# Sliding attention run as one pipeline over its four blocks, with a branch projection in split terms

## The edit

- `wa` is split like every other unit and multiplied in three terms; the transposed output is kept as two parts, `OATh` and `OATl`, written by ScalarE (high) and VectorE (low) instead of half each as one copy.
- The attention's output `OBT` is put where the queries `QT2` were, and `GT` where `OBT` was.
- The loops over blocks and groups become one loop of 19 steps: logits and a branch half unit in steps 0 to 15, the transposes of the weights two steps behind, the mixed values of a block from step 6 on in every fourth step.
- The first three half units of `gb` stand in steps 16 to 18.
- A weight group of a block waits only for the same group's transposes of the block before.

```diff
-            planned(("wa", s), UNIT, wcols(flat2("w_branch_a"), 256 * s, 256), raw=True)
+            planned(("wa", s), UNIT, wcols(flat2("w_branch_a"), 256 * s, 256))
...
-        OAT = at_(22016, 4096).rearrange("p (c t) -> p c t", c=NC)
+        OATh, OATl = [parts_at(x, 4096).rearrange("p (c t) -> p c t", c=NC) for x in (22016, 17920)]
...
-        OBT = at_(17920, 4096).rearrange("p (c t) -> p c t", c=NC)
+        OBT = QT2
...
-                matmuls(e, ps, [(v[:, cc, j * 128:(j + 1) * 128], OAT[:, cc, :]) for cc in range(NC)],
-                        ("ps", ("wa", s, j)), *([("slot", m)] if j else []))
+                matmuls(e, ps, [x for cc in range(NC) for x in three(
+                    v[0][:, cc, j * 128:(j + 1) * 128], v[1][:, cc, j * 128:(j + 1) * 128],
+                    OATh[:, cc, :], OATl[:, cc, :])], ("ps", ("wa", s, j)), *([("used", m)] if j else []))
...
-            for n in range(NB):
-                SSv, PT, L, k0 = span1(n)
-                for g in range(6):
-                    if g < 4:
...
-                        branch_pe(e, w, 4 * n + g)
-                    if g > 1:
-                        w.wait_ge(*at_point("weights", n, g - 2))
...
+            for q in range(19):
+                if q < 16:
+                    logits_pe(e, w, q // 4, q % 4)
+                    branch_pe(e, w, q)
+                else:
+                    gate_b_pe(e, w, q - 16)
+                if q >= 6 and q % 4 == 2:
+                    mixed_values_pe(e, w, (q - 6) // 4)
+                if 2 <= q < 18:
+                    turn_weights_pe(e, w, (q - 2) // 4, (q - 2) % 4)
...
+            for q in range(19):
+                if q < 16:
+                    masked_dve(e, w, q // 4, q % 4)
+                if 0 < q <= 16:
+                    weights1_dve(e, w, (q - 1) // 4, (q - 1) % 4)
+                if q < 16:
+                    branch_dve(e, w, q)
+                elif q % 2 == 0:
+                    split_lo(e, w, U["gb", q // 2 - 8] + 1)
...
-                        w.wait_ge(*at_point("pt_pe", n - 1) if n else at_point("ps", ("tk", NB - 1)))
+            w.wait_ge(*at_point("pt_pe", n - 1, g) if n else at_point("ps", ("tk", NB - 1)))
...
         def join_pe(e, w):
-            for s in range(4):
-                m = U["gb", s]
-                v = unit(w, m)
-                cols_major(e, w, ("gb", s, 0), v, 0)
-                cols_major(e, w, ("gb", s, 1), v, 128, ("used", m))
-                if s == 2:
+            for f in range(3, 8):
+                gate_b_pe(e, w, f)
+                if f == 5:
                     ada_pe(e, w, 3)
```

More of the change, by code:

```diff
@@ L853, in span1 @@
             L = 128 if n == 0 else 256
-            return (SQ[:, 0:16 * L].rearrange("p (h k) -> p h k", h=16),
+            return (SQ.rearrange("p (h k) -> p h k", h=16)[:, :, 0:L],
                     TM[:, 0:16 * L].rearrange("p (k h q) -> p k h q", h=16, q=128), L, max(n - 1, 0) * 128)
@@ L875, in branch_pe @@
                 m = U["wa", s]
-                w.wait_ge(*at_point("landed", m))
-                v = cview(slot_view(m), 256)
+                v = unit(w, m)
                 ps = bank(w, ("wa", s, j))
-                w.wait_ge(*at_point("oat", "act"))
-                w.wait_ge(*at_point("oat", "dve"))
-                matmuls(e, ps, [(v[:, cc, j * 128:(j + 1) * 128], OAT[:, cc, :]) for cc in range(NC)],
-                        ("ps", ("wa", s, j)), *([("slot", m)] if j else []))
+                w.wait_ge(*at_point("oat_low"))
+                matmuls(e, ps, [x for cc in range(NC) for x in three(
+                    v[0][:, cc, j * 128:(j + 1) * 128], v[1][:, cc, j * 128:(j + 1) * 128],
+                    OATh[:, cc, :], OATl[:, cc, :])], ("ps", ("wa", s, j)), *([("used", m)] if j else []))
         def branch_act(e, w, f):
@@ L923, in turn_a_pe, with turn_a_high, turn_a_low @@
                     transposes(e, w, ("ta", blk, j0), [OA[:, blk, j * 128:(j + 1) * 128] for j in range(j0, j0 + 4)])
-        def turn_a(put, e, w, j0, name):
+        def turn_a_high(e, w):
             for blk in range(NB):
-                k = ("ta", blk, j0)
-                put(e, w, k, OAT[:, j0:j0 + 4, blk * 128:(blk + 1) * 128], psum(k).rearrange("p (k t) -> p k t", k=4),
-                    ("oat", name))
+                for j0 in (0, 4):
+                    k = ("ta", blk, j0)
+                    put_hi(e, w, k, OATh[:, j0:j0 + 4, blk * 128:(blk + 1) * 128], psum(k).rearrange("p (k t) -> p k t", k=4))
+        def turn_a_low(e, w):
+            for blk in range(NB):
+                for j0 in (0, 4):
+                    k, tk = ("ta", blk, j0), slice(blk * 128, (blk + 1) * 128)
+                    put_lo(e, w, k, OATl[:, j0:j0 + 4, tk], psum(k).rearrange("p (k t) -> p k t", k=4),
+                           OATh[:, j0:j0 + 4, tk], ("oat_low",))
         def sliding_pe(e, w):
@@ new lines, in sliding_pe, with logits_pe @@
+            for q in range(19):
[8 more added lines that the diff above has]
+                    turn_weights_pe(e, w, (q - 2) // 4, (q - 2) % 4)
+        def logits_pe(e, w, n, g):
+            SSv, PT, L, k0 = span1(n)
+            for par in range(2):
+                ps = bank(w, ("lg", n, g, par))
+                for m in range(2):
+                    h = 4 * g + par + 2 * m
+                    names = [("ps", ("lg", n, g, par))] if m else []
+                    matmuls(e, ps[:, m * L:(m + 1) * L],
+                            [(QT2[par * 64:par * 64 + 64, h // 2, n * 128:(n + 1) * 128],
+                              KT2[par * 64:par * 64 + 64, h // 4, k0:k0 + L])], *names)
@@ new lines, in turn_weights_pe, with mixed_values_pe @@
+        def turn_weights_pe(e, w, n, g):
+            SSv, PT, L, k0 = span1(n)
+            w.wait_ge(*at_point("weights", n, g))
+            for kt in range(L // 128):
+                transposes(e, w, ("tp", n, g, kt),
+                           [SSv[:, 4 * g + j, kt * 128:(kt + 1) * 128] for j in range(4)], ("pt_pe", n, g))
+        def mixed_values_pe(e, w, n):
+            SSv, PT, L, k0 = span1(n)
+            w.wait_ge(*at_point("pt", n))
+            for g in range(4):
+                ps = bank(w, ("pv", n, g))
+                for par in range(2):
+                    for kt in range(L // 128):
+                        ins = e.matmul(
+                            ps[par * 64:par * 64 + 64, 0:256].rearrange("p (m q) -> p m q", m=2),
+                            SK[:, k0 // 128 + kt, 256 + g * 64:256 + (g + 1) * 64],
+                            PT[:, kt, 4 * g + par:4 * g + par + 3:2, :],
+                            start=(kt == 0), stop=(kt == L // 128 - 1), skip_group_check=True)
+                ins.then_inc(P.sem, P.up(("ps", ("pv", n, g)), ("pv_pe", n)))
@@ L976, in sliding_act, with gate_b_pe @@
+        def gate_b_pe(e, w, f):
+            s, j = f // 2, f % 2
+            m = U["gb", s]
+            cols_major(e, w, ("gb", s, j), unit(w, m), 128 * j, *([("used", m)] if j else []))
         def sliding_act(e, w):
@@ L982, in sliding_act @@
                 if s == 0:
-                    turn_a(put_act, e, w, 0, "act")
+                    turn_a_high(e, w)
                 if s < 5:
@@ L990, in sliding_act @@
                         psum(("tk", blk)).rearrange("p (k t) -> p k t", k=4), ("kt2", 0))
[L991 to L1011, removed]
@@ new lines, in sliding_act @@
+            for q in range(19):
+                if q < 16:
+                    n, g = q // 4, q % 4
+                    SSv, PT, L, k0 = span1(n)
+                    hs = slice(4 * g, 4 * g + 4)
+                    w.wait_ge(*at_point("neg", n, g))
+                    for h in range(4 * g, 4 * g + 4):
+                        e.activation(SSv[:, h, :], SSv[:, h, :], ACT.Exp, bias=nrow1[:, h:h + 1],
+                                     accum_out=den1[:, h:h + 1])
+                    e.activation(es1[:, hs], es1[:, hs], ACT.Exp).then_inc(A.sem, A.up(("exp", n, g)))
+                    branch_act(e, w, q)
+                else:
+                    gate_b_act(e, w, q - 16)
+                if q >= 6 and q % 4 == 2:
+                    n = (q - 6) // 4
+                    for g in (0, 2):
+                        put_act(e, w, ("pv", n, g), OBT[:, 2 * g:2 * g + 2, n * 128:(n + 1) * 128],
+                                psum(("pv", n, g))[:, 0:256].rearrange("p (m q) -> p m q", m=2), ("swa", "act"))
+                if 2 <= q < 18:
+                    n, g = (q - 2) // 4, (q - 2) % 4
+                    SSv, PT, L, k0 = span1(n)
+                    if n:
+                        w.wait_ge(*at_point("pv_pe", n - 1))
+                    for kt in range(L // 128):
+                        k = ("tp", n, g, kt)
+                        put_act(e, w, k, PT[:, kt, 4 * g:4 * g + 4, :], psum(k).rearrange("p (k t) -> p k t", k=4), ("pt", n))
@@ L1013, in sq_dst, with gate_b_act @@
+        def gate_b_act(e, w, f):
+            s, j = f // 2, f % 2
+            if j == 0:
```

(61 more changed lines are left out.)

## What the kernel has to compute

```python
y_a = o_a.reshape(bsz, seqlen, GLA_VW) @ w_branch_a[l]          # 512x1024 @ 1024x1024
q = partial_rope(rmsnorm(sq ...), cos, sin)                     # 16 heads of 64, 4 kv heads
k = partial_rope(rmsnorm(sk ...), cos, sin)
o_b = swa_sink_attention(q, k, sv, attn_sinks[l])               # 4 blocks of 128 queries, 256 keys each
y_b = o_b.reshape(bsz, seqlen, SWA_QW) @ w_branch_b[l]
merged = jax.nn.sigmoid(gate_a) * y_a + jax.nn.sigmoid(gate_b) * y_b
x = x + merged @ w_out[l]
```

## Where the time went without the edit

| what | value |
|---|---|
| time, median of 3 runs | 3446.72 us (3443.87 to 3448.47) |
| the three runs' own times | 3446.72, 3443.87 and 3448.47 us |
| the profiled execution, which is one run of this kernel: its span (no time of its own is listed beside it) | 3443.8 us |
| TensorE matmul busy | 3311.3 us, 96% of the span |
| VectorE busy | 2667.5 us, 77% |
| ScalarE busy | 1394.7 us, 40% |
| sliding attention's blocks, 304 to 478 us | TensorE busy 162.85 of 174 us |

### Its profile

One profiled execution on the slowest core, in us unless ns is written; L12 is line 12 of the kernel. 1 busy time (PEld: TensorE's weight loads), 2 busy tenths in 40 slices (PEclk: granted clock), 3 DMA queues, 4 the chain that ended last, 5 costly groups with the idle time before them and its releaser, 6 DMA issues. The chain is left out here.

```text
span 3443.8 us, 46427 instructions
## 1 busy us (share of the span) xinstructions
PE 3311.3 (96%) x18703; PEld 2918.5 (85%) x18703; DVE 2667.5 (77%) x4619; ACT 1394.7 (40%) x1902; POOL 794.3 (23%) x532
## 2 busy tenths in 40 slices
PE   8999999999999899999999999899999899999998
PEld 7968578889999898888887876899999898888887
DVE  5556556369998996888888697669999896888888
ACT  4324542333333674333333535333333574333333
POOL 0000000004434331333331000003434330333332
PEclk9999999999999999999999999999999999999999
DMA  7302154238888998999996210327898999999996
GB/s 251 122 29 78 50 177 159 92 117 309 310 308 317 298 356 313 370 369 355 358 366 237 80 50 11 112 100 286 303 322 298 308 346 341 353 357 362 364 357 245
DMA packets 330794, 855.56 MB, mean 248 GB/s; under 512 B 22545, under 2 KB 188353, under 8 KB 297426
## 3 DMA queue, kind: packets, MB, share of 16 engines
q1 hardware_dynamic: 256850, 584.12, 48.7%
q0 software_dynamic: 73728, 268.47, 20.9%
HBM read 746.58 MB, written 105.93 MB: 248 GB/s over the span
## 5 line engine op out<-in xcount | busy, mean ns | idle before, releaser
L293 PE MATMUL ps<-ht_hi,parts 128*128 128x384 f32 (+2 forms) x5088 | 1371.0, 347 | 29.8 <-DVE parts L276 29.5
L293 PEld LDWEIGHTS ps<-ht_hi,parts 128*128 128x128 f32 x5088 | 933.6, 190 | 77.9 <-DVE parts L276 41.6
L276 DVE TENSOR_TENSOR parts<-ring,parts 128x2048 fp32r<-128x2048 f32 (+1 forms) x317 | 724.1, 2284 | 340.3 <-ACT parts L268 339.9
L268 ACT ACTIVATE parts<-ring 128x2048 fp32r<-128x2048 f32 (+1 forms) x317 | 606.6, 1914 | 813.2 <-PE ps L1526 676.3
L293 PE MATMUL ps<-ht_lo,parts 128*128 128x384 f32 (+2 forms) x2544 | 876.0, 344 | 0.0
L335 ACT ACTIVATE scr<-ps 128x384 f32<-128x384 f32 (+2 forms) x497 | 240.5, 504 | 936.7 <-PE ps L293 484.8
L1890 POOL DMA_INDIRECT scr<-in_p_rows_u,cst x256 | 401.9, 1570 | 893.0 <-DVE scr L1760 571.6
L1890 POOL DMA_INDIRECT scr<-in_peer_v,cst x256 | 376.7, 1471 | 751.8 <-DVE xres L1777 605.5
L1526 PE MATMUL ps<-parts,ht_lo 128*128 128x512 f32 x2304 | 527.4, 389 | 0.0
L1526 PE MATMUL ps<-parts,ht_hi 128*128 128x512 f32 x2232 | 511.1, 389 | 0.0
L1526 PEld LDWEIGHTS ps<-parts,ht_lo 128*128 128x128 f32 x2304 | 432.5, 188 | 89.7
(11 more groups left out here) (264 smaller groups left out, 2608.1 us busy)
## 6 DMA issues: line engine op xcount, KB each, us to landing
ring<-in_peer_u SPq DMA_DIRECT2D x128, 1024.0 KB, 7.6
ring<-in_peer_v SPq DMA_DIRECT2D x128, 1024.0 KB, 7.7
hbuf<-scr SPq DMA_DIRECT2D x128, 384.0 KB, 8.7
gbuf<-scr SPq DMA_DIRECT2D x96, 512.0 KB, 7.9
scr<-gbuf SPq DMA_DIRECT2D x64, 768.0 KB, 9.3
scr<-hbuf SPq DMA_DIRECT2D x64, 768.0 KB, 11.7
ring<-in_w_in SPq DMA_DIRECT2D x35, 1024.0 KB, 5.4
xres<-in_w_ada SPq DMA_DIRECT2D x24, 512.0 KB, 5.4
```

The costliest lines, as they stand in the source:

```text
L268: e.activation(halves(m)[0], slot_view(m)[:, 0:units[m][0]], ACT.Copy).then_inc(A.sem, A.up(("hi", m)))
L276: e.tensor_tensor(lo, slot_view(m)[:, 0:units[m][0]], hi.bitcast(F32), ALU.subtract).then_inc(V.sem, V.up(("lo", m), ("slot", m)))
L293: ins = e.matmul(ps, l, r, start=(i == 0), stop=(i == n - 1))
```

## On the chip

Change in run time: -0.33%.

| | before | after |
|---|---|---|
| time, median of 20 runs each | 3446.32 us (3434.95 to 3451.71) | 3433.90 us (3431.68 to 3442.70) |
| ratio | | 0.9967, 95% interval 0.9961 to 0.9974 |
| span of the profiled execution | 3443.8 us | 3431.0 us (its own time 3432.81 us) |

The change makes the kernel faster by 11 us (9 to 13 by the interval); 20 us were forecast. To see where the rest went, the stretch is cut at points that both kernels pass with the same work done: the first logits, the modulation product (the 16 small products of line 564, `L564`, that `ada_pe` forms from VectorE's sums; the first behind the last block is meant; six of the eight half units of the second gate are done by then in both), the second such product (behind the second branch's projection) and the third (in the output projection). Starts are from the two timelines of TensorE, in us.

A forecast was written before the change was run, and what follows sets the result against it. TensorE was taken to bound the changed stretch: 10.4 us from the split, 10.4 from closed drains and 3 from the clock, less 4 for a new wait, make 20 us, hence 3426 us, range 3416 to 3436.

The forecast's parts named there:

- The split saves 10.4 us: First branch's projection: a half unit falls from 6.97 us in plain float32 to 5.67 us in split terms, eight save 10.4 us.
- The drains at the ends of the four blocks close: Ends of the four blocks: TensorE's idle 2.59 us each is filled with other work, saving about 10.4 us.
- The clock gives 3 us back: Blocks: the clock, averaging 0.92 in the third block, fell around the drain; without drains 3 us come back.
- The three terms: Blocks: split projection 10.4 us, closed drains 10.4 us and clock 3 us, all counted as savings.
- The modulation product's new wait: Behind the blocks: three gate half units cover 16.5 us, VectorE's sums need 20 to 22; TensorE waits about 4 us.
- The strongest way to slower: Pipeline's 19 steps: late ScalarE and VectorE hold PSUM banks 2 us each, new wait doubles; about 3460 us; slower 0.03.

## Looking back

### Why the prediction was right in its direction and range, and what it mis-sized

The time, 3433.9 us, lies in the stated range of 3416 to 3436 us, near its upper end: 20 us were forecast, 11 us came (9 to 13 by the interval). The main cause of the outcome is that the pipeline over the blocks takes the drains out of sliding attention, so that TensorE's work sets the pace there and the shorter split projection counts: in the traces 24 us go from the first logits to the modulation product. The two parts need each other: the split projection alone, in the old block order, gave nothing (3445.8 against 3444.1 us), the pipeline with the projection left in plain float32 gave 2 to 3 us (3441.8 against 3444.1), both together 11. Then three half units of the second gate, moved ahead, are missing as cover for that product, and TensorE waits 5.8 us and runs slow behind it. With the gate put back behind the blocks the kernel took 3428.7 us, 15 to 17 us less than before and about 5 us less than the whole change.

- **The split saves 10.4 us (eight half units at 5.67 us instead of 6.97).** The size holds in the pipeline, where a half unit takes 5.7 to 5.8 us, about 10 us for eight, and where leaving the projection in plain float32 cost about 8 us (ratio 0.9990 instead of 0.9967). It does not hold by itself, and the sum counted it as a term that does. With the split alone the stretch from the last transposes ahead of the drain to the next block's logits grew from 9.5 to 12.5 us in the second block: half of that is longer waits, because a block's last weights come from VectorE's in-order chain, and half the clock, 0.66 there. The idle 2.6 us per block in the trace of before was the sign: it said that at a block's end another engine was the bound.
- **The drains at the ends of the four blocks close, 10.4 us.** Right: TensorE's idle time in the blocks fell from 10.3 to 1.1 us, so 9.2 us came. What is left is one wait of 1.07 us, for a PSUM bank that VectorE had still to read.
- **The clock gives 3 us back.** Right in kind: the mean granted clock in the blocks rose from 0.97 to 1.00 in the two traces. Its size was 4.3 us, since the clock had fallen in the first block too and not only in the third. The three terms together were put at 23.8 us, and the stretch gave 23.9; that they agree so closely is luck, as about 10, 9.2 and 4.3 us stand for 10.4, 10.4 and 3.
- **The modulation product's new wait takes about 4 us.** This is the step that failed, by its size. VectorE's sums ended 22.2 us after the last mixed values, just past the forecast 20 to 22, and the wait was 5.8 us. And the forecast had no slow clock behind the wait: the next piece, product to second product, took 61.1 instead of 57.5 us. Together that is 9.4 us instead of 4. Moving the product behind the gate, and loading and splitting the gate's last unit first, took this whole loss out of the profiled execution (225.1 us from first logits to second product instead of 234.8); over its five timed runs it brought 4 us, and why not more is not shown.
- **What the sum left out.** The blocks start 1.25 us later; 0.86 us of it is TensorE waiting for a split that VectorE reaches later, since it now writes eight low parts (4.87 us) where it wrote four copies. And the output projection took 1.5 us longer, with the clock at 0.95 instead of 1.00, after a wait of 1.22 us for VectorE's low part that stood there before the change too. That one also came with the split alone (36.32 us against 34.84), so it is not the pipeline's doing alone; the cause was not tried.
- **The strongest way to slower, PSUM banks held by late ScalarE and VectorE steps.** It did not come: one wait of 1.07 us in 19 steps. Its price was also added up wrong: 2 us in each of 19 steps and 4 us more of waiting lift 3426 us to 3468 us, not to about 3460.

Still open: why the clock fell behind the product. With the wait filled by 5.45 us of repeated products it still fell, to 0.79 over 8 us, so idle time is not the whole reason; and behind a wait of 2.36 us, with the product moved behind the gate, it stayed at 1.00. That chance of the execution can play a part is seen at another wait: behind the 1.06 to 1.07 us wait in the blocks it stayed up in three traces of the pipeline with the split projection and fell in two, though these kernels are alike up to there (half units of 5.84 to 5.86 us in three, 7.38 and 7.40 us in two).

### What to carry to other kernels

When an engine in the stretch shows short drains, look at what the other engines do in them before adding up savings: a saving on the busy engine counts only where the drain is closed too, and here the shorter projection alone was worth nothing, the pipeline alone 2 to 3 us, and both together 11 us, or 15 to 17 us with the gate left behind the blocks. When work is moved ahead, ask what it covered where it stood: six half units hid the loads and sums for one small product and three did not, which cost about 5 us; moving that product of 1.8 us back by two half units brought 3 to 4 us by the medians.

### What the runs showed of the hardware

- The mean granted clock of a whole execution and its time go together. Of 34 runs of the kernel before, the eight at 0.984 took 3447.0 us in the mean, the eleven at 0.985 3445.3 and the eight at 0.986 3441.8. At 0.985 the whole change took 3434.1 us (8 runs) and the split projection alone 3445.0 (2 runs), so comparing runs of one clock gives the same picture as the ratios.
- The clock does not fall after every wait: after 5.78 us idle it was 0.50, the lower of its two levels (1.2 instead of 2.4 GHz), and a product of 1.84 us took 3.54 us; after 2.36 us idle, in the kernel with the product behind the gate, it stayed at 1.00; after the same 1.22 us ahead of the output projection it stayed at 1.00 in the kernel before and was 0.59 to 0.79 over the next 7.4 us in the six other traces (0.77 in the whole change).
- The loads of a tail that asks for everything at once kept the 16 DMA engines at 336 to 402 GB/s, and with the last gate unit loaded first TensorE ran beside 375 to 381 GB/s at full clock without a gap for 16 us.
